# The last eighteen gathers of a PEER layer wait for a nearer value product

## The chip, the cores and the metric

The kernel runs on one Trainium2 chip, on all 8 NeuronCores at once. Each core runs the same program on its own 64 tokens. No core talks to another, but they read the same weights and the same table from the chip's memory. The metric is the device time of the slowest core, in microseconds (us).

## What is computed

A decoder block on 512 tokens of width 1024: a combined projection, a retention branch and a convolution branch, a gated merge and then a PEER feed-forward layer. The PEER layer is what the change touches:

```python
q = (hf @ w_query).reshape(t, PEER_HEADS, 2, PEER_HALF)
scores = einsum('thpd,hpnd->thpn', q, sub_keys)
s1, i1 = top_k(scores[:, :, 0], 16)
s2, i2 = top_k(scores[:, :, 1], 16)
best, pos = top_k(s1[..., :, None] + s2[..., None, :], 16)
e1, e2 = i1 at pos // 16, i2 at pos % 16
experts = e1 * 128 + e2
gates = softmax(best)
u = u_tab[experts]       
a = gelu(einsum('td,tkd->tk', hb, u)) * gates
out = einsum('tk,tkd->td', a, v_tab[experts])
```

Each of 8 heads picks 16 experts for a token, so 128 rows of u and 128 of v. The tables u and v have 16384 rows of 1024 float32 numbers each. The result is x + out, followed by a final RMSNorm.

## The kernel before

**Tiling.** A core has 64 tokens with 128 experts each: 8192 pairs of rows, in 64 tiles of 128. The host has put the tables side by side, so one row of `table` is 2048 numbers (8 KB): the u row, then the v row. A tile is thus 1 MB, fetched by one indirect DMA that GpSimd issues (line 844). It goes into one of 8 slots of `rows` (`G_SLOTS = 8`, tile g in slot g % 8).

**What happens to a tile g.** TensorE spreads the tokens' normalised rows over the tile's 128 partitions (job `("BC", g)`, line 626). VectorE multiplies this with the u half and sums along the row (line 1173), which gives 128 dot products. ScalarE takes gelu of them (line 786), VectorE multiplies by the gates into `wide_w` (line 1186), and TensorE adds the weighted v half into the accumulating PSUM bank: job `("V", g)`, 8 matmuls of line 635. We call this the value product of tile g. It is the last reader of the tile's slot.

**Batches.** Gelu, gates and value products run on pairs of tiles, (0, 1), (2, 3) and so on to (58, 59), and on single tiles for the last four (`SINGLES = 4`). TensorE's order of jobs is a list that is written out, `JOBS`; every job ends with an increment of the one semaphore `pe_done`, so `done(engine, job)` is a wait for `pe_done` to reach the job's position in that list plus 1. A wait for a later job includes all earlier ones.

**GpSimd's loop.** From tile 8 on, each gather waits for the value product of the tile that had its slot, `("V", g - 8)`. The last two tiles, 62 and 63, are fetched in halves: first the u halves of both, then the v halves of both, each 0.5 MB (line 854). The value products of 62 and 63 wait for their v halves alone. Nothing else stands in GpSimd's queue behind the gathers.

**Other transfers.** SyncE loads the weights in blocks of 1 MB. The last of them belong to the fourth part of the query projection and are read after the seventh batch of tiles. Later on only the output goes over another queue.

**The end.** After value product 63, ScalarE squares and sums the result (line 797), TensorE sums over the halves (line 581), and ScalarE and VectorE scale and send the output in two parts of 128 KB (lines 800 to 802, 1214 to 1219, 377).

Of the kernel before, what the change touches and what calls it, by code (L numbers as in the profile page):

```python
# [88 lines left out]
W_SLOTS = 10  # L89
LATE_SLOTS = 8  # L90
G_SLOTS = 8
Z_SLOTS = 8
WARM = (4, 9)
SINGLES = 4
# [40 lines left out]
def last_read(slot):  # L135

    return max((load for load, w in zip(LOADS, LOAD_SLOT) if w == slot), key=JOB_AT.get)
# [26 lines left out]
def build(nc, xw, weights, table, keys, consts, params, rowp, rope, out):  # L164
# [3 lines left out]
    def at(name, shape, kb, dt=F32):  # L168
        return nc.alloc_sbuf_tensor_at(name, shape, dt, offset=base + int(kb * KB))


    rows = at("rows", [P, G_SLOTS, 2, D], 0)
    xr = at("xr", [P, WT, D], 0)
# [38 lines left out]
    def more(name, shape, dt=F32):  # L212
        n = 4
        for s in shape[1:]:
            n *= s
        t = at(name, shape, top[0], dt)
        top[0] += (n + 31) // 32 * 32 / KB
        return t
# [34 lines left out]
    ge = more("ge", [P, TILES])  # L253
    wide_w = more("wide_w", [P, Z_SLOTS, 2, (TOKS // 2 + 1) * NT - 1])
    rdiag = more("rdiag", [P, P])
# [29 lines left out]
    def bc(ap, axis, n):  # L285
        ap = ap.unsqueeze(axis)
        shape = list(ap.shape)
        shape[axis] = n
        return ap.to_broadcast(shape)
# [8 lines left out]
    def sem(name):  # L298
        return ctx.enter_context(nc.semaphore(name))
# [6 lines left out]
    w_in = [sem(f"w_in{i}") for i in range(len(SLOT_KB))]  # L306
    row_in = [sem(f"row_in{i}") for i in range(G_SLOTS)]
    last_v_in = [sem(f"last_v_in{i}") for i in range(2)]
# [22 lines left out]
    def done(eng, job):  # L331

        eng.wait_ge(pe_done, JOB_AT[job] + 1)
# [11 lines left out]
    @block.sync  # L345
    def _(sp):
        def load(i):
            if LOAD_AFTER[i] is not None:
                done(sp, LOAD_AFTER[i])
            sp.dma_start(wslot[LOAD_SLOT[i]][:, :], weights[i]).then_inc(w_in[LOAD_SLOT[i]], 16)  # L350

        def load_x(tt):
            sp.dma_start(xr[:, tt, :], xw[tt * P:(tt + 1) * P, :]).then_inc(x_in[tt], 16)  # L353

        sp.dma_start(xr[:, WT - 1, 0:HD], xw[SEQ - P:SEQ, 0:HD]).then_inc(x_in[WT - 1], 16)
        sp.dma_start(prm[:, :], params).then_inc(prm_in, 16)
        sp.dma_start(wslot[0][:, 0:D], weights[0][:, 0:D]).then_inc(q_left_in, 16)
        sp.dma_start(wslot[0][:, D:], weights[0][:, D:]).then_inc(w_in[0], 16)
        load(1)
        load(2)  # L360
        sp.dma_start(thin_rope[:, :], rope).then_inc(rope_in, 16)
        for tt in range(WT - 1):
            load_x(tt)
        sp.dma_start(cst[:, P:], consts).then_inc(cst_in, 16)
        for i in range(3, 6):
            load(i)
        for i in range(6, FIRST_LOAD["RO"] + 2):
            load(i)
        sp.dma_start(thin_rows[:, :], rowp).then_inc(rowp_in, 16)
        for i in range(FIRST_LOAD["GB"], FIRST_LOAD["QT0"] + 2):  # L370
            load(i)
        done(sp, last_read(W_SLOTS - 1))
        sp.dma_start(wide(keyT[:, :, :]), keys).then_inc(key_in, 16)
        for i in range(FIRST_LOAD["QT1"], len(LOADS)):
            load(i)
        sp.wait_ge(fin_done, 1)
        sp.dma_start(out[:, 0:2 * P], x1[:, 0:2 * P]).then_inc(out_done, 16)
        sp.wait_ge(out_done, 16)

    @block.tensor  # L380
    def _(pe):
# [247 lines left out]
        def add_rows(g):  # L629

            n, slot = g % NT, g % G_SLOTS
            for half in range(2):
                for th in range(2):
                    q = 2 * half + th
                    mm = pe.matmul(psum[q * 32:(q + 1) * 32, ACC, :], wide_w[:, g % Z_SLOTS, th, NT - 1 - n:NT - 1 - n + T // 2],  # L635
                                   rows[:, slot, 1, half * HD:(half + 1) * HD], start=False, stop=(g == TILES - 1))
# [168 lines left out]
    @block.gpsimd  # L805
    def _(pool):
        steps = [0]

        def step(ins):
            ins.then_inc(pool_step, 1)  # L810
            steps[0] += 1
            return steps[0]

        pool.memset(ident, 1.0).then_inc(ident_done, 1)
        pool.wait_ge(ident_done, 1)
        pool.affine_select(ident, ident, [[-1, P]], ALU.is_equal, 0.0, base=0, channel_multiplier=1).then_inc(ident_done, 1)
        pool.memset(wide_w[:, :, :, :], 0.0).then_inc(zero_done, 1)
        pool.memset(mean512[:, :], 1.0 / (CH * P)).then_inc(pair_done, 1)
        pool.wait_ge(ident_done, 2)
        for half in range(2):  # L820
            pool.tensor_tensor(pair[:, half, :], ident[:, 0:T], ident[:, T:], ALU.add).then_inc(pair_done, 1)

        pool.wait_ge(cs_done, 2)
        for j in range(2):
            pool.wait_ge(kraw_done, j + 1)
            for w in range(2):
                n = step(pool.tensor_tensor(ktmp[:, 2 * j + w, :], kraw[:, j, :], cs[:, w, :], ALU.mult))  # L827
        pool.wait_ge(pool_step, n)
        pool.tensor_tensor(krot[:, 0, :], ktmp[:, 0, :], ktmp[:, 3, :], ALU.subtract).then_inc(krot_done, 1)
        pool.tensor_tensor(krot[:, 1, :], ktmp[:, 1, :], ktmp[:, 2, :], ALU.add).then_inc(krot_done, 1)  # L830

        pool.wait_ge(cst_in, 16)
        done(pool, last_read(LATE_SLOTS))
        pool.wait_ge(pair_done, 3)
        for q in range(2 * TOKS):
            tq = q % TOKS
            pool.tensor_copy(sel[:, :, q * RANKS:(q + 1) * RANKS], bc(pair[:, 0, tq * NT:(tq + 1) * NT], 2, RANKS)).then_inc(sel_done, 1)  # L837

        for g in range(TILES - 2):
            if g % NT == 0:  # L840
                pool.wait_ge(idx_done, g // NT + 1)
            if g >= G_SLOTS:
                done(pool, ("V", g - G_SLOTS))
            pool.indirect_dma_start(rows[:, g % G_SLOTS, :, :].rearrange("p a d -> p (a d)"), None, table,  # L844
                                    bass.IndirectOffsetOnAxis(idx[:, g // SNT, g % SNT:g % SNT + 1], 0)).then_inc(row_in[g % G_SLOTS], 16)

        pool.wait_ge(idx_done, SUBS * STAGES + 1)
        for part in range(2):
            for i in range(2):
                g = TILES - 2 + i  # L850
                if part == 0:
                    done(pool, ("V", g - G_SLOTS))
                arrived = row_in[g % G_SLOTS] if part == 0 else last_v_in[i]
                pool.indirect_dma_start(rows[:, g % G_SLOTS, part, :], None, table.rearrange("n (a d) -> (n a) d", a=2),
                                        bass.IndirectOffsetOnAxis(last_idx[:, i, part:part + 1], 0)).then_inc(arrived, 16)

    @block.vector
    def _(dve):
# [318 lines left out]
        def weigh(k):  # L1177

            g, n = BATCHES[k].start, len(BATCHES[k])
            s = g // SNT  # L1180
            if g >= Z_SLOTS:
                done(dve, ("V", g + n - 1 - Z_SLOTS))
            dve.wait_ge(gelu_done, k + 1)
            dst = wide_w[:, g % Z_SLOTS:g % Z_SLOTS + n, :, NT - 1:NT - 1 + T // 2:NT]
            gates = gm[:, s, g % SNT:g % SNT + n, :].rearrange("p g (h q) -> p g h q", h=2)
# [136 lines left out]
```

## Time and profile before

| | before |
|---|---|
| device time, median of 3 runs | 341.37 us (339.42 to 341.71) |
| the profiled execution's own time | 338.99 us |
| its span on the slowest core (core 6) | 337.2 us |
| spans of the cores | 332.6 to 337.2 us |
| TensorE matmul busy | 264.8 us (79%) |
| VectorE busy | 184.6 us (55%) |
| ScalarE busy | 56.7 us (17%) |
| GpSimd busy | 75.5 us (22%) |
| moved by DMA | 106.89 MB, mean 317 GB/s |
| of it by the gathers' queue | 67.11 MB, 59.2% of 16 engines' span |

The span is the time from the first to the last instruction of one core. Busy shares are averages over stages with different limits; what limits a stage is read from what its engines wait for. Matmul records are pipelined and their ends are modelled. The granted clock is the share of full speed at which TensorE ran, 1.0 standing for 2.4 GHz and 0.5 for 1.2 GHz.

### The profile page before, as it was taken

The page shows a single profiled execution, that of the slowest core. Times are in us where ns is not written, and L with a number is a line of the kernel's source. Part 1 is how long each engine was busy: PE and PEld are TensorE (multiplying, and loading weights), DVE is VectorE, ACT ScalarE, POOL GpSimd, SP SyncE. Part 2 cuts the span into 40 slices and gives each one's busy share as a digit, 9 for nine tenths or more (in the row PEclk, how much of TensorE's full clock was granted, in tenths as well). Part 3 has the DMA queues.
Part 4 walks back from the last instruction along what each step waited for, and adds up shares of the span by engine and source line. Part 5 has one row for each costly group of instructions (what it writes and reads, how often), then busy time and mean ns, then how long its engine had stood idle before and what let it go on. Part 6 is the DMA issues. An engine that isn't in the chain of part 4 may idle for free.

```text
span 337.2 us, 4612 instructions; the slowest of 8 cores (332.6 to 337.2 us)
## 1 busy us (share of the span) xinstructions
PE 264.8 (79%) x1604; PEld 128.7 (38%) x1604; DVE 184.6 (55%) x708; ACT 56.7 (17%) x114; POOL 75.5 (22%) x98
## 2 busy tenths in 40 slices
PE   8999999999999888578785795476676758567692
PEld 7998544588445454222342231121221112121120
DVE  2232699691411177787567864788444434344443
ACT  4142004013320323230014000030000000000003
POOL 2000036000030026222422243222423323222400
PEclk9997989898999999977999799987979698787878
DMA  6999999999999969999999999999999999999991
GB/s 130 347 331 342 329 342 327 335 336 335 327 331 328 327 198 283 324 332 322 348 325 340 347 310 350 336 334 329 324 339 339 342 334 340 333 332 332 335 332 52
DMA packets 16066, 106.89 MB, mean 317 GB/s; under 512 B 1798, under 2 KB 2310, under 8 KB 3756
## 3 DMA queue, kind: packets, MB, share of 16 engines
q0 software_dynamic: 9504, 67.11, 59.2%
q1 hardware_dynamic: 6252, 39.10, 35.5%
q10 hardware_dynamic: 288, 0.39, 0.3%
q8 instruction: 13, 0.21, 0.2%
q14 instruction: 9, 0.07, 0.1%
HBM read 106.33 MB, written 0.26 MB: 316 GB/s over the span
## 4 chain that ended last, share of the span: by engine, by line
DMA 49%; PE 35%; DVE 6%; issue 3%; POOL 3%; SPq 2%; ACT 1%; POOLq 0%; DVEq 0%; ACTq 0%
DMA rows<-table,idx 39%; PE psum L422 9%; DMA wslot<-weights 6%; PE psum L635 5%; DMA rows<-table,last_idx 5%; PE psum L492 4%; PE psum L518 4%; DVE rows L1173 3%; PE psum L437 3%; PE psum L410 3%; PE psum L626 2%; POOL rows L844 2%; PE psum L507 1%; PE psum L543 1%; SPq L353 1%
## 5 line engine op out<-in xcount | busy, mean ns | idle before, releaser
L1173 DVE SCALAR_TENSOR_TENSOR rows<-rows,psum 128x1024 f32<-128x1024 f32 x64 | 78.1, 1221 | 63.2 <-DMA rows<-table,idx 58.8
L626 PE MATMUL psum<-hsplit,sel 64*128 64x512 f32 x256 | 52.1, 495 | 56.3 <-DVEq L872 55.9
L844 POOL DMA_INDIRECT rows<-table,idx x62 | 58.9, 950 | 149.1 <-PE psum L635 115.6
L635 PE MATMUL psum<-rows,wide_w 128*32 128x512 f32 x512 | 79.7, 749 | 2.6 <-DMA rows<-table,last_idx 1.4
L626 PEld LDWEIGHTS psum<-hsplit,sel 64*128 64x128 f32 x256 | 22.4, 212 | 98.2 <-DVEq L872 92.8
L786 ACT ACTIVATE ge<-dots 128x2 f32<-128x2 f32 (+1 forms) x34 | 6.9, 203 | 160.7 <-DVE rows L1173 160.5
L635 PEld LDWEIGHTS psum<-rows,wide_w 128*32 128x32 f32 x512 | 15.5, 128 | 46.1 <-issue 33.3
L942 DVE SCALAR_TENSOR_TENSOR cacc<-cpad,prm,cacc 128x64 f32<-128x64 f32 x120 | 30.3, 331 | 0.1
L410 PE MATMUL psum<-xT,wslot 128*128 128x96 f32 (+1 forms) x160 | 19.9, 289 | 0.5 <-DMA wslot<-weights 0.5
L410 PEld LDWEIGHTS psum<-xT,wslot 128*128 128x128 f32 x160 | 19.8, 206 | 1.3 <-issue 1.3
L422 PE MATMUL psum<-wslot,hT 128*64 128x512 f32 (+1 forms) x96 | 19.5, 557 | 0.0
L827 POOL TENSOR_TENSOR ktmp<-kraw,cs 128x512 f32<-128x512 f32 x4 | 5.2, 1327 | 46.6 <-ACT kraw L685 46.6
L492 PE MATMUL psum<-xT,wslot 128*128 128x512 f32 x32 | 15.3, 640 | 0.0
L422 PE MATMUL psum<-wslot,hnT 128*64 128x256 f32 x128 | 15.1, 383 | 0.1
L1186 DVE TENSOR_TENSOR wide_w<-ge,gm 128x16 f32<-128x16 f32 (+1 forms) x34 | 6.4, 187 | 15.9 <-ACT ge L786 15.9
L518 PE MATMUL psum<-scm,xr 128*128 128x256 f32 x64 | 14.6, 391 | 0.0
L518 PEld LDWEIGHTS psum<-scm,xr 128*128 128x128 f32 x64 | 12.6, 196 | 1.8
L837 POOL CAST sel<-pair 128x64 fp32r<-128x64 f32 x16 | 2.9, 236 | 38.8 <-issue 38.8
L422 PEld LDWEIGHTS psum<-wslot,hnT 128*64 128x64 f32 x128 | 9.1, 137 | 5.7 <-issue 2.0
L422 PEld LDWEIGHTS psum<-wslot,hT 128*64 128x64 f32 x96 | 6.9, 142 | 10.2 <-issue 9.0
L1121 DVE SCALAR_TENSOR_TENSOR picked<-cst,pf,cande 128x54 bf16<-128x54 f32 (+1 forms) x56 | 10.7, 256 | 0.0
L492 PEld LDWEIGHTS psum<-xT,wslot 128*128 128x128 f32 x32 | 6.5, 204 | 8.1 <-issue 8.1
(184 smaller groups left out, 229.1 us busy)
## 6 DMA issues: line engine op xcount, KB each, us to landing
wslot<-weights SPq DMA_DIRECT2D x33, 1024.0 KB, 19.2
xr<-xw SPq DMA_DIRECT2D x3, 512.0 KB, 16.7
wslot<-weights SPq DMA_DIRECT2D x2, 512.0 KB, 8.5
keyT<-keys SPq DMA_DIRECT2D x1, 1024.0 KB, 10.1
rows<-table,idx POOLq DMA_INDIRECT x62, 18.3
xr<-xw SPq DMA_DIRECT2D x1, 256.0 KB, 3.4
xr<-xw ACTq DMA_DIRECT2D x1, 256.0 KB, 3.6
cst<-consts SPq DMA_DIRECT2D x1, 173.0 KB, 17.1
```

The costliest lines, as they stand in the source:

```text
L410: mm = pe.matmul(b[:, t * n:(t + 1) * n], w[:, c, :], rhs[:, c, :], start=(c == 0), stop=(c == DC - 1))
L422: mm = pe.matmul(b[half * T:(half + 1) * T, 0:n], lhs(c), w[:, q, half * n:(half + 1) * n], start=(c == 0), stop=(c == chunks - 1))
L437: mm = pe.matmul(b[half * T:(half + 1) * T, 0:2 * P], lhs(c), w[:, half * HD + piece * 2 * P:half * HD + (piece + 1) * 2 * P], start=(fres ...
L492: mm = pe.matmul(b, w[:, c, :], xT[:, c, :], start=(c == 0), stop=(c == DC - 1))
L518: mm = pe.matmul(b[:, j * H * T:(j + 1) * H * T], xr[:, mt, c * P:(c + 1) * P], scm[:, mt, :], start=(mt == 0), stop=(mt == WT - 1))
L626: mm = pe.matmul(psum[:, BANK["BC", g][half], :], sel[tok, g % NT, :], hsplit[tok, part, :], start=(part == 0), stop=(part == 1))
L635: mm = pe.matmul(psum[q * 32:(q + 1) * 32, ACC, :], wide_w[:, g % Z_SLOTS, th, NT - 1 - n:NT - 1 - n + T // 2], rows[:, slot, 1, half * HD ...
L786: act.activation(ge[:, batch.start:batch.stop], dots[:, batch.start:batch.stop], ACT.Gelu).then_inc(gelu_done, 1)
L844: pool.indirect_dma_start(rows[:, g % G_SLOTS, :, :].rearrange("p a d -> p (a d)"), None, table, bass.IndirectOffsetOnAxis(idx[:, g // SNT ...
L942: ins = dve.scalar_tensor_tensor(cacc[:, ch, :], src, PR("dww", ch * TAPS + k), cacc[:, ch, :], ALU.mult, ALU.add)
L1121: n_k = step(dve.scalar_tensor_tensor(picked[:, k, 0:n], C("iota")[:, 0:n], pf[:, s, k:k + 1], cande[:, s, 0:n], ALU.is_equal, ALU.mult, a ...
L1173: dve.scalar_tensor_tensor(u, u, 1.0, psum[:, b:b + 2, :].rearrange("p b d -> p (b d)"), ALU.mult, ALU.mult, accum_out=dots[:, g:g + 1]).t ...
```

## The change

From tile 46 on, a gather waits for the value product of the tile five back, where it waited for the one eight back. This holds for the whole-tile gathers 46 to 61 and for the first half of 62 and 63: eighteen tiles. The slots, their number and the order of everything else stay as they are.

```diff
 G_SLOTS = 8
+NEAR_FROM, NEAR = 46, 5
 Z_SLOTS = 8
...
             if g >= G_SLOTS:
-                done(pool, ("V", g - G_SLOTS))
+                done(pool, ("V", g - (NEAR if g >= NEAR_FROM else G_SLOTS)))
             pool.indirect_dma_start(rows[:, g % G_SLOTS, :, :].rearrange("p a d -> p (a d)"), None, table,
...
                 if part == 0:
-                    done(pool, ("V", g - G_SLOTS))
+                    done(pool, ("V", g - NEAR))
                 arrived = row_in[g % G_SLOTS] if part == 0 else last_v_in[i]
```

## Rows read from the trace of the kernel before

**Rows 1.** The page's slices: busy tenths of the DMA engines in 40 slices
```profile
DMA  6999999999999969999999999999999999999991
```

**Rows 2.** The page's chain that ended last, shares by line
```profile
DMA rows<-table,idx 39%; PE psum L422 9%; DMA wslot<-weights 6%; PE psum L635 5%; DMA rows<-table,last_idx 5%; PE psum L492 4%; PE psum L518 4%; DVE rows L1173 3%; PE psum L437 3%; PE psum L410 3%; PE psum L626 2%; POOL rows L844 2%; PE psum L507 1%; PE psum L543 1%; SPq L353 1%
```

**Rows 3.** The page's groups: busy us, mean ns | idle before, releaser
```profile
L1173 DVE SCALAR_TENSOR_TENSOR rows<-rows,psum 128x1024 f32<-128x1024 f32 x64 | 78.1, 1221 | 63.2 <-DMA rows<-table,idx 58.8
```

**Rows 4.** Timeline of VectorE, dots of tiles 39, 41, 55, 59: start, us
```profile
256.62 1.22 DVE L1173 SCALAR_TENSOR_TENSOR rows<-rows,psum 128x1024 f32<-128x1024 f32 x1 [1.83 <-DMA rows<-table,idx]
...
262.50 1.22 DVE L1173 SCALAR_TENSOR_TENSOR rows<-rows,psum 128x1024 f32<-128x1024 f32 x1 [1.91 <-DMA rows<-table,idx]
...
306.93 1.22 DVE L1173 SCALAR_TENSOR_TENSOR rows<-rows,psum 128x1024 f32<-128x1024 f32 x1 [2.46 <-DMA rows<-table,idx]
...
319.12 1.22 DVE L1173 SCALAR_TENSOR_TENSOR rows<-rows,psum 128x1024 f32<-128x1024 f32 x1 [1.64 <-DMA rows<-table,idx]
```

**Rows 5.** Timeline of GpSimd: gathers of tiles 46, 48, halves of 62, 63
```profile
259.99 0.94 POOL L844 DMA_INDIRECT rows<-table,idx  x1 [3.99 <-PE psum L635]
...
267.73 0.94 POOL L844 DMA_INDIRECT rows<-table,idx  x1 [5.56 <-PE psum L635]
...
312.16 0.94 POOL L854 DMA_INDIRECT rows<-table,last_idx  x1 [5.29 <-PE psum L635]
...
315.89 0.94 POOL L854 DMA_INDIRECT rows<-table,last_idx  x1 [0.30 <-issue]
```

**Rows 6.** Stretches of 2 us at the end, cores 6 and 7
```profile
core 6: us, PE busy (x) PEld busy (x) DVE busy (x) ACT busy (x) POOL busy (x), PEclk, DMA share, GB/s
324.00:326.00 2.00, 2.00 (x16) 0.56 (x12) 0.36 (x2) 0.00 (x0) 0.00 (x0) 0.81 0.96 336
326.00:328.00 2.00, 1.36 (x12) 0.46 (x12) 1.42 (x4) 0.20 (x1) 0.00 (x0) 1.00 0.95 377
328.00:330.00 2.00, 0.73 (x8) 0.00 (x0) 1.66 (x4) 0.20 (x1) 0.00 (x0) 1.00 0.42 170
330.00:332.00 2.00, 1.83 (x16) 0.32 (x16) 0.72 (x3) 1.40 (x2) 0.00 (x0) 1.00 0.04 16
...
core 7: us, PE busy (x) PEld busy (x) DVE busy (x) ACT busy (x) POOL busy (x), PEclk, DMA share, GB/s
324.00:326.00 2.00, 0.83 (x8) 0.00 (x0) 1.40 (x4) 0.20 (x1) 0.00 (x0) 1.00 0.62 254
326.00:328.00 2.00, 0.96 (x8) 0.16 (x8) 1.16 (x3) 0.96 (x2) 0.00 (x0) 0.88 0.10 41
```

**Rows 7.** The chain that ended last, in order of time: its last transfer
```profile
315.89 15.30 DMA rows<-table,last_idx
...
331.24 1.11 PE psum L635 x8
```

**Rows 8.** The first gather: its issue, and its time from issue to landing
```profile
123.57 1.14 POOL L844 DMA_INDIRECT rows<-table,idx  x1 [24.71 <-DVE idx L1141]
...
DMA to landing us min/median/max: 8.0/8.0/8.0
```

**Rows 9.** DMA issues by line: KB each, median us from issue to landing
```profile
rows<-table,idx POOLq DMA_INDIRECT x62, 18.3
...
out<-x SPq DMA_DIRECT2D x1, 128.0 KB, 1.7
```

**Rows 10.** Stretches of 20 us of core 6 (columns as in rows 6)
```profile
260.00:280.00 20.00, 13.65 (x76) 4.05 (x72) 8.53 (x17) 0.61 (x3) 5.63 (x6) 0.75 0.99 336
280.00:300.00 20.00, 13.26 (x88) 3.67 (x80) 7.99 (x16) 0.61 (x3) 7.51 (x8) 0.90 0.98 338
300.00:320.00 20.00, 14.01 (x72) 4.12 (x72) 8.78 (x16) 0.61 (x3) 5.64 (x6) 0.74 0.99 329
```

**Rows 11.** Timeline of TensorE: value products of 56 and 57, 58 and 59
```profile
315.03 1.92 PE L635 MATMUL psum<-rows,wide_w 128*32 128x512 f32 x16
...
321.13 3.47 PE L635 MATMUL psum<-rows,wide_w 128*32 128x512 f32 x16
```

## The prediction

> **What bounds the kernel now.** I read four views: the page's DMA slices, the chain of work that ended last, the timeline of VectorE, TensorE and GpSimd over the last 80 us, and the table of stretches for the end of all cores. In the slices [rows 1] the reader is to see that the 16 DMA engines are busy at nine tenths or more in every slice from the second to the last but one. The chain [rows 2] says the same: 39% of the span is the whole-row gathers, 5% the four half gathers. VectorE's dot product, the first reader of a landed tile, runs 78.1 us in 64 pieces and sits idle 63.2 us before them, 58.8 of it for a gather [rows 3]. So from the first gather on the kernel goes at the pace of the transfers, and an issue counts only if the DMA engines would run dry without it.
>
> The pace: the dot of tile 39 starts at 256.62 and that of tile 59 at 319.12 (number 63 is the last of 64) [rows 4]: 20 tiles in 62.5 us, 3.13 us per tile. Each of these dots starts as its tile lands.
>
> **The change, part by part.** It adds no instruction and removes none. For tiles 46 to 63, GpSimd waits for the value product of tile g-5 where it waited for g-8. The counter is cumulative, so the slot is free as before; the wait only comes three tiles later, 3 x 3.13 = 9.4 us. Behind the waiting instruction on GpSimd stand only the later gathers. SyncE has nothing left but the output, and it does not wait for GpSimd. What is at stake is the store of gathers that are issued and not yet landed: six tiles shrink to three.
>
> *The stretch of pairs (tiles 47 to 62, eight pairs).* Value products come in pairs. Call T the start of the pair's second dot. GpSimd issues the first gather that waits for the pair at T + 3.37 with TensorE at full clock (256.62 to 259.99), and at T + 5.23 when it runs slow (262.50 to 267.73, and 306.93 to 312.16) [rows 4, 5]. The instruction takes 0.94 us. After the change the gather released by products 2j and 2j+1 is tile 2j+5, and at T the tiles 2j+2, 2j+3 and 2j+4 are still under way: 3 x 3.13 = 9.4 us of work for the engine that is last.
>
> The others are ahead of it. At the end of core 6 the engines' share is 0.95, 0.42 and 0.04 in three stretches of 2 us [rows 6], so the mean engine has work for 2.8 us after 326, to 328.8, while the last packet lands at 331.2 [rows 7]: a lead of 2.4 us. That leaves 9.4 - 2.4 = 7.0 us of cover for the mean engine.
>
> How long after its instruction a gather moves its first byte no row shows directly. The first gather starts at 123.57, takes 1.14 and lands after 8.0 us [rows 8]; 131.6 - 124.7 = 6.9 us hold the start and the transfer. If it had the engines alone the transfer is 3.1 us and the start 3.7; if it shared them evenly with weight loads it is 6.2 and the start 0.6. Weight loads did run then (the DMA digits are full before the first gather), and a 128 KB output transfer on idle engines lands in 1.7 us altogether [rows 9], so I take 0.9 and keep 0.6 to 3.7.
>
> Need against cover: full clock 3.37 + 0.94 + 0.9 = 5.2 us; slow 5.23 + 0.94 + 0.9 = 7.1 us; cover 7.0. The granted clock is 0.75, 0.90 and 0.74 in the three stretches of 20 us [rows 10], mean 0.80; between levels of 1.0 and 0.5 that is 40% of the time at 1.2 GHz, so about 3.2 of the eight pairs are slow. In these the mean engine is just fed, those ahead of it idle for a microsecond or two, and the last one, on which the landing hangs, still has 9.4 - 7.1 = 2.3 us in store. Cost: 8 x 0.1 at most if the mean engine were what counts; I take 0.2 us.
>
> *The end.* The left half of 62 waits for product 57, whose pair of products starts at 315.03 and ends at 316.95; the left half of 63 waits for product 58, half way through the 3.47 us from 321.13, so at about 322.9 [rows 11]. Then three issues follow at 1.24 us each (the four of before end at 315.89 + 0.94 [rows 5]): left 63 at 323.2, right 62 at 324.4, right 63 at 325.7, the last ready to move at 325.7 + 0.94 + 0.9 = 327.5. The last half tile is 1.6 us of transfer. The last engine must start it at 331.2 - 1.6 = 329.6, the mean one at 328.8 - 1.6 = 327.2. The last one does not notice, the mean one waits 0.3 us. Nothing is added to the end.
>
> *What it can give.* The engines that are ahead wait more often, so their lead shrinks. This helps only if the rate they leave is taken up by the last. The rows favour that: core 6 goes at 336 GB/s with a share of 0.96 while core 7's share is 0.62, and at 377 with 0.95 once core 7's share is 0.10; then 170 at 0.42, which is 405 per full set of engines [rows 6]. One engine's pace thus rises as others stop. After 328 core 6 still moves 170 x 2 + 16 x 2 = 372 KB; evenly spread at 340 GB/s that is 1.1 us, so with perfectly even engines the end comes at 329.1 and not 331.2: 2.1 us sooner. The lead is only trimmed, and half the freed rate can go to the neighbour: I take half, 1.0 us. (The Trainium skill, HBM Reference, Specifications (TRN2), says that two cores of a pair share one stack's bandwidth, about 358 GB/s each when both stream and about 425 for one alone. Here it is 336 with both at work and 377 to 405 with the neighbour done [rows 6], the same picture a little lower.)
>
> The sum: -1.0 + 0.2 = -0.8 us. The profiled execution took 338.99 us with a span of 337.2 (1.8 around it) and would go to 338.2; it lies 2.4 under the median of the runs, 341.37, so I forecast 341.37 - 0.8 = 340.6 us.
>
> **Rivals.**
> - *The last engine is slow by itself.* Then the others' waits leave it nothing it can use, and nothing is gained: 341.4 us, 341.6 with the 0.2. For it: the lag has built up in a steady queue, where each engine had work all the time. Against it: the rise to 405. (The Trainium skill, DMA: Bandwidth & Descriptors, says of two of the engines that they are usually slower, with its guess at a port shared with the descriptor rings. By this rule the time stays as it is. No view here names engines.)
> - *The engines run dry (slower).* The place is the first gather of each pair, the price is need minus cover. At a start of 2.0 us the slow pairs fall 1.2 us short: 3.2 x 1.2 = 3.8 us, 345.2 us. At the bound of 3.7 it is 3.2 x 2.9 + 4.8 x 1.0 = 14 us, 355 us. It decides from about 1.9 us of start, where the loss passes 1%. Against it speaks the 1.7 us in which a whole 128 KB transfer starts, moves and reports [rows 9]; for it, that this is another queue. (The Trainium skill, DMA: Bandwidth & Descriptors, Specifications, states about 1 us to the first byte for a transfer issued by GpSimd; by it the sum would be that above.)
> - *Only the end is late.* If product 58 is as late as in the slow pairs, T + 5.23 = 324.35 [rows 4], every later issue slips by 1.15 us and right 63 can move at 328.7, 1.5 us after the mean engine wants it: 341.4 + 1.5 = 342.9 us.
> - *Full evening out:* 341.4 - 2.1 = 339.3 us.
>
> **How the numbers follow.** Partial evening 0.45 (its own range 339.6 to 341.4), no use of the freed rate 0.22, full evening 0.11, a late end 0.10, engines dry 0.12, of which about 0.10 beyond 1%. A measurement of this kernel can tell about 1% (3.4 us) from no change; the three runs shown span 2.3 us, which adds about a microsecond to each edge. The range 338.5 to 343.8 leaves out 0.07 below and 0.12 above. Faster than 337.96 would need more than the full evening out, or a better pairing of cores: 0.05. Slower than 344.8: 0.10. Within 1%: 0.85.
>
> **What would show it.** The gather of tile 46 is issued after product 41, at about 269 (it was 259.99); from there to the end the time from issue to landing falls from about 18.3 us [rows 9] to some 10. Right: the DMA share in 270 to 320 stays 0.97 or more, dots keep 3.1 us apart, and the shares after 326 fall off more steeply. The rival of own pace shows as the same tail with the same end. Wrong: shares of 0.90 or less, with GB/s below 320, in 280 to 320, and dots 3.4 us apart; or full shares until 322 and then a hole, with the last half gather landing more than 4 us after its issue on idle engines.

## The result and the profile after

| | before | after |
|---|---|---|
| median | 341.34 us (31 runs) | 342.89 us (31 runs) |
| ratio after / before | | 1.0049, 95% interval 1.0032 to 1.0067 |
| profiled execution | 338.99 us | 344.94 us |
| slowest span | 337.2 us (core 6) | 343.2 us (core 1) |

The kernel got slower by 1.55 us (342.89 - 341.34), half a per cent. The forecast was 0.8 us faster. The time lies inside the forecast range, but it moved the other way, and the interval of the ratio excludes a gain. In some executions the cores of one die show a lower granted clock and take some per cent longer: the ratios leave these out, and e9 to e12, where nearly every execution was of that kind, are compared by the mean span of cores 4 to 7 in the executions in which these ran undisturbed. The two profiled executions differ by 6.0 us, much more than the medians. By tile 45 the dots already stand at 277.46 on core 1 after and at 275.65 on core 6 before, 1.8 us that the change can't have made. So the profiles are read here for where it happens, and the ratios for how much.

The page's slices of the kernel after, DMA busy tenths and GB/s in 40 slices of 8.6 us:

```profile
DMA  7999999999999949999999999999999999999991
GB/s 176 273 331 336 338 339 335 332 343 332 334 324 323 330 141 276 305 331 333 343 321 340 336 329 336 340 329 316 334 343 334 339 335 306 292 337 320 322 319 53
```

The digits look as in [rows 1]. The rates do not: from the 34th slice on, where the change acts, they are 306, 292, 337, 320, 322 and 319. The stretches of core 1 say it again (columns as in rows 6):

```profile
280.00:300.00 20.00, 15.08 (x82) 4.17 (x84) 7.95 (x15) 0.61 (x3) 5.62 (x6) 0.71 0.96 301
300.00:320.00 20.00, 13.45 (x84) 3.94 (x80) 7.94 (x15) 0.61 (x3) 5.61 (x6) 0.83 0.99 328
```

Before it was 338 and 329 [rows 10]. A share of 0.96 goes with 11% less data: the share of busy DMA engines hides a queue that is nearly empty, and GB/s shows it.

The chain that ended last shows the mechanism. Here it is for the kernel after, in order of time from 277 us (start, us, what), short pieces left out:

```profile
277.46 1.24 DVE rows L1174 x2
...
278.80 1.22 PE psum L627 x3
280.02 1.91 PE psum L636 x8
281.93 0.26 issue
282.19 9.09 DMA rows<-table,idx
...
291.30 1.24 DVE rows L1174 x2
...
296.03 8.00 DMA rows<-table,idx
...
304.05 1.24 DVE rows L1174 x2
...
308.78 8.05 DMA rows<-table,idx
...
316.86 1.24 DVE rows L1174 x2
```

Before, the chain's last transfer hung 15.30 us in the queue [rows 7] and the median gather 18.3 [rows 9]. Now the chain is a closed loop. A pair's second dot (tile 45) starts at 277.46. The dot itself (1.24 us), TensorE's matmuls of line 627, which spread the rows of coming tiles (1.22), and the pair's first value product (line 636, 1.91) bring it to the issue of a gather 4.73 us later. This gather lands after 9.09 us as tile 49, whose dot starts at 291.30. The loop spans four tiles. Its turns take 13.84, 12.75 and 12.81 us (differences of the dots' starts), while four tiles at the transfers' pace take 12.5. Every turn thus loses 0.2 to 1.3 us, and nothing is in store to win it back. The dot now waits for a gather that was just issued, where it waited before for one that had long stood in the queue and came at the transfers' rate.

Over all eight cores, dot 45 to dot 61 takes 49.98 us before and 50.94 after (means of eight differences of the dots' start times): +0.96 us. From dot 61 to the square of the finished sum on ScalarE (line 797, 798 after) it is 7.30 before and 8.52 after: +1.2 us. Dots 15 to 31, where nothing is changed, take 47.34 and 46.94, which shows how far one execution can be trusted. Both the stretch of pairs and the end got longer.

### The profile page after: what moved, and what is told of

The parts are those of the page before. It is cut to its first block, busy times and chain, and to the rows that moved or that the text cites. A ratio compares the mean times of both kernels' runs of the same rounds, so it can differ in the third digit from the quotient of the medians.

```text
span 343.2 us, 4612 instructions; the slowest of 8 cores (334.2 to 343.2 us)
## 1 busy us (share of the span) xinstructions
PE 271.8 (79%) x1604; PEld 129.4 (38%) x1604; DVE 184.1 (54%) x708; ACT 56.7 (17%) x114; POOL 75.5 (22%) x98
## 4 chain that ended last, share of the span: by engine, by line
PE 42%; DMA 37%; DVE 11%; issue 4%; SPq 2%; POOL 2%; ACT 1%; POOLq 0%; DVEq 0%; ACTq 0%
DMA rows<-table,idx 29%; PE psum L423 10%; PE psum L636 7%; DVE rows L1174 6%; DMA wslot<-weights 6%; PE psum L519 4%; PE psum L493 4%; PE psum L627 4%; PE psum L438 4%; PE psum L411 3%; DMA rows<-table,last_idx 2%; POOL rows L845 1%; PE psum L508 1%; PE psum L544 1%; DVE picked L1122 1%
## 5 line engine op out<-in xcount | busy, mean ns | idle before, releaser
L627 PE MATMUL psum<-hsplit,sel 64*128 64x512 f32 x256 | 53.3, 504 | 53.1 <-DVEq L873 51.1
L636 PE MATMUL psum<-rows,wide_w 128*32 128x512 f32 x512 | 83.7, 784 | 2.3 <-DMA rows<-table,last_idx 2.3
L411 PEld LDWEIGHTS psum<-xT,wslot 128*128 128x128 f32 x160 | 19.9, 206 | 3.0 <-issue 2.0
L423 PE MATMUL psum<-wslot,hT 128*64 128x512 f32 (+1 forms) x96 | 18.9, 545 | 0.0
L493 PE MATMUL psum<-xT,wslot 128*128 128x512 f32 x32 | 13.9, 593 | 0.0
L463 PE MATMUL psum<-hs 128*128 128x256 f32 x26 | 7.7, 460 | 1.3 <-DVE hs L875 1.3
## 6 DMA issues: line engine op xcount, KB each, us to landing
keyT<-keys SPq DMA_DIRECT2D x1, 1024.0 KB, 10.4
```

What stands on the lines that cost most here:

```text
L411: mm = pe.matmul(b[:, t * n:(t + 1) * n], w[:, c, :], rhs[:, c, :], start=(c == 0), stop=(c == DC - 1))
L423: mm = pe.matmul(b[half * T:(half + 1) * T, 0:n], lhs(c), w[:, q, half * n:(half + 1) * n], start=(c == 0), stop=(c == chunks - 1))
L463: pe.matmul(psum[:, ACC, 0:H * T], hs[:, 0, 0:P], hs[:, 0, :], start=True, stop=True)
L493: mm = pe.matmul(b, w[:, c, :], xT[:, c, :], start=(c == 0), stop=(c == DC - 1))
L627: mm = pe.matmul(psum[:, BANK["BC", g][half], :], sel[tok, g % NT, :], hsplit[tok, part, :], start=(part == 0), stop=(part == 1))
```

## Experiments

The kernels ran in four groups (e1 to e4, e5 to e8, e9 to e12, e13 to e15), each on a chip of its own beside the kernel before, whose time differs from chip to chip. So only ratios and differences within a group compare. The lengths between dots that follow are means of the eight cores of one profiled execution each.

- **Loop theory:** what counts is the time from a landed tile to the landing of the gather that it releases. If that exceeds the tiles in between at 3.13 us each, every turn loses the difference; if not, nothing is lost.
- **Depth theory:** each tile missing from the queue costs something in itself, in proportion.
- **End theory:** only the late half gathers of tiles 62 and 63 cost.

**The lone gather (e5).** The duration that the prediction had to bound:

```diff
-                done(pool, ("V", g - G_SLOTS))
+                done(pool, ("V", g - (1 if g in (34, 42, 50) else G_SLOTS)))
```

> The kernel before, but gathers 34, 42 and 50 wait for the value product of the tile just before them, so that each is issued into an empty queue. This measures the disputed duration by itself, from the start of the issue to the landing of 1 MB. Prediction's terms: 0.94 us of instruction, 0.9 to the first byte, 2.6 to 3.1 of transfer: 4.4 to 5 us. Loop theory: 6.5 to 8 us. The time as a whole gets some 3 times (release and landing, about 10 us) longer.

The timeline of core 0, GpSimd's issue of gather 34 into an empty queue, and of VectorE, its dot:

```profile
237.23 0.94 POOL L844 DMA_INDIRECT rows<-table,idx  x1 [23.06 <-PE psum L635]
...
244.42 1.22 DVE L1173 SCALAR_TENSOR_TENSOR rows<-rows,psum 128x1024 f32<-128x1024 f32 x1 [9.77 <-DMA rows<-table,idx]
```

On this core a gather with nothing ahead of it is ready 7.19 us after its issue starts; gathers 42 and 50 took 6.81 and 7.31 (dot minus issue for each). Core 0 is not every core, though. The same gather 34 on core 1:

```profile
236.79 0.93 POOL L844 DMA_INDIRECT rows<-table,idx  x1 [24.11 <-PE psum L635]
...
242.60 1.22 DVE L1173 SCALAR_TENSOR_TENSOR rows<-rows,psum 128x1024 f32<-128x1024 f32 x1 [8.85 <-DMA rows<-table,idx]
```

Here it is 5.81 us. All three lone gathers take 5.4 to 5.9 us on cores 1, 3, 5 and 6, and 6.8 to 7.6 us on cores 0, 2, 4 and 7, so one core of each neighbouring pair is the quick one; no run shows why. Seven more gathers follow each lone one at 1.2 us each, so nothing is ahead of it, but something is behind. The stretches of core 0 tell what the time is made of:

```profile
238.00:240.00 2.00, 0.00 (x0) 0.00 (x0) 0.00 (x0) 0.00 (x0) 1.39 (x3) 0.81 0.47 94
240.00:242.00 2.00, 0.00 (x0) 0.00 (x0) 0.00 (x0) 0.00 (x0) 1.59 (x2) 0.81 0.89 295
242.00:244.00 2.00, 0.00 (x0) 0.00 (x0) 0.00 (x0) 0.00 (x0) 1.50 (x2) 0.50 0.96 250
```

The share of 0.47 between 238 and 240 puts the first byte at about 239.1: 1.8 us after the start of the issue, as the prediction had it (0.94 + 0.9). By the packets' own start times the first one moves 1.6 us after the start of the issue on the quick cores and 1.7 to 2.9 on the others. Wrong is what follows: here 5.3 us pass until the dot starts, and 3.8 to 5.5 over all cores, not 3.1. On core 0 the rate climbs slowly (94, 295, 250 GB/s), and the dot has to wait for the last of the 16 engines. The run (a single one) took 364.44 us beside 334.42, so three drained queues cost 10.0 us each.

**The two parts by themselves (e1, e2).**

```diff
 # e1: only gathers 46 to 61 keep the new wait
-                    done(pool, ("V", g - NEAR))
+                    done(pool, ("V", g - G_SLOTS))
 # e2: only the halves of 62 and 63 keep it
-                done(pool, ("V", g - (NEAR if g >= NEAR_FROM else G_SLOTS)))
+                done(pool, ("V", g - G_SLOTS))
```

> Only the whole-tile gathers 46 to 61 wait for the value product five back; the u halves of 62 and 63 wait for eight back again (which here adds nothing beyond the queue order behind 61). Loop theory: the gather that a pair of value products releases needs about 8 us from issue to landing, and with about 4.7 us from the pair's dot to the issue the loop over four tiles takes 12.7 to 13.8 us where four tiles at the transfer pace take 12.5. It predicts most of the loss here: +1.0 to +1.6 us, ratio 1.003 to 1.005. End theory (the loss comes from the late halves of 62 and 63 alone): ratio 1.000.

> Gathers 46 to 61 wait for eight back as in the kernel before; only the u halves of 62 and 63 wait for five back. Loop theory: 0 to +0.5 us, ratio 1.000 to 1.0015. End theory: the whole loss, +1.7 us, ratio 1.005.

e1: 1.0059 (1.0033 to 1.0085). e2: 1.0038 (1.0019 to 1.0057). The end theory falls with e1, which gives the last halves their old wait and still loses it all: dots 45 to 61 take 51.06 us in it and 49.79 in e3 (below, no loss) on the same chip. But the loop theory had missed e2: it gave the end at most 1.0015. The two parts don't add up either, 2.0 + 1.3 us against 1.55 for the whole (2.1 in e14 below). They are not cleanly apart: in e1 the halves stand in GpSimd's queue behind gathers 60 and 61, which are late, and from dot 61 to the square it takes 8.23 us (7.35 in e3). The chain of e2's slowest core shows why the end alone costs:

```profile
308.83 1.24 DVE rows L1174 x2
...
310.17 1.10 PE psum L627 x4
311.26 3.10 PE psum L636 x16
314.36 0.69 PE psum L627 x4
...
315.17 0.94 POOL rows L855
...
319.55 0.93 POOL rows L855
320.48 0.27 issue
320.75 6.44 DMA rows<-table,last_idx
```

The last half gather is issued at 320.75, where only the two halves issued just before are still ahead of it, and it takes 6.44 us. Over the cores of e2 the last half takes 5.4 to 6.7 us, against 5.4 to 7.6 for the lone 1 MB in e5: the time does not halve with the bytes. In the profile after, the four half gathers have a median of 6.8 us from issue to landing; before, the last one took 15.3 [rows 7] but had been issued 9.8 us before dot 61, which starts at 325.66 there:

```profile
rows<-table,last_idx POOLq DMA_INDIRECT x4, 6.8
```

**How far back (e3, e4, e6, e8, e7).** Value product six back instead of five from 46; then five, four and six back from tile 16 on; and five for even, six for odd tiles, which relieves just the first gather of each pair.

```diff
-NEAR_FROM, NEAR = 46, 5
+NEAR_FROM, NEAR = 46, 6     # e3;  e4: 16, 5;  e6: 16, 4;  e8: 16, 6;  e7: 16, 5 and NEAR + g % 2
```

> As the changed kernel, but six back instead of five. Loop theory: one tile more of cover (3.1 us) is more than the loop lacks (0.2 to 1.3 us), so the loss is gone: ratio 0.998 to 1.0005. Depth theory (every gather fewer in the queue slows the transfers in proportion): two thirds of the loss, ratio 1.003. End theory: about 1.002, as the last halves are issued one tile earlier than in the changed kernel.

> Five back from tile 16 on instead of from 46 on: 48 tiles instead of 18. Loop theory: the loss grows with the number of loops, 23 pairs instead of 8; somewhat less than three times, since in the first part the dots are held back by other work: +3 to +5 us, ratio 1.009 to 1.015. End theory: unchanged, ratio 1.005.

> Four back from tile 16 on. Loop theory: the first gather of a pair (now the even tile) is released when only two further tiles and the pair's rest are under way: the loop of pair to pair-after-next spans 4 tiles for the second tile, with release 4.7, second issue 1.24 and 8 us: about 14 us for 12.5, so some 0.75 us per pair over 23 pairs: +15 to +20 us, ratio 1.045 to 1.06. Depth theory in proportion to the gathers taken away (four thirds of five back): ratio 1.015 to 1.02.

> Six back from tile 16 on. Loop theory: no loss, and if holding back the engines that are ahead helps the last one, a gain: ratio 0.996 to 1.001. Depth theory: two thirds of the loss of five back from 16, ratio 1.006 to 1.009.

> From tile 16 on even tiles wait for five back, odd ones for six back; the halves at the end wait for five back. So the first gather of each pair, which had waited for the first value product of the pair, now waits for the second one of the pair before, while the second gather waits as in the changed kernel. Loop theory (only the first gather of a pair is late): most of the loss of five back from 16 is gone, ratio 1.000 to 1.003. Depth theory: ratio 1.008 to 1.012, near five back from 16.

| value product | from 46 | from 16 |
|---|---|---|
| four back | | 1.1055 (1.1002 to 1.1108) |
| five back | 1.0049 (1.0032 to 1.0067) | 1.0257 (1.0227 to 1.0287) |
| even five, odd six | | 1.0141 (1.0121 to 1.0161) |
| six back | 0.9996 (0.9974 to 1.0018) | 1.0094 (1.0066 to 1.0123) |

e3 went as the loop theory has it: one tile more of cover and nothing is lost. e4, e6 and e7 lost more than any theory had said beforehand (e6, whose ratio rests on two runs, twice the loop theory's number), and e7 and e8 came out nearer to the numbers of the depth theory. The four-back chain of core 0 has the loop on every turn:

```profile
283.47 1.24 DVE rows L1174 x2
...
286.84 0.94 POOL rows L845
287.78 0.30 issue
288.08 9.61 DMA rows<-table,idx
...
297.72 1.24 DVE rows L1174 x2
...
301.09 0.94 POOL rows L845
302.02 0.30 issue
302.33 10.62 DMA rows<-table,idx
...
312.97 1.24 DVE rows L1174 x2
```

Four tiles now take 14.25 and 15.25 us instead of 12.5: the pair's second gather waits for the second value product and lands behind the first. Its rates are 283, 265 and 301 GB/s in the three stretches of 20 us from 260. My estimate of 14 us a turn was near the smaller of the two.

For five back from 16, the extra loss is not late in the kernel. Dots 15 to 31 take 51.45 us (mean of eight cores) against 47.34 in the kernel before, while dots 45 to 61 take 50.36. The stretches of e4 (core 2), and below them those of the same core in the kernel before:

```profile
160.00:180.00 20.00, 13.81 (x94) 5.49 (x90) 10.97 (x60) 3.01 (x7) 2.83 (x3) 0.83 0.81 270
180.00:200.00 20.00, 14.58 (x84) 4.75 (x84) 14.49 (x60) 2.03 (x5) 5.62 (x6) 0.83 0.86 281
200.00:220.00 20.00, 13.99 (x72) 4.02 (x72) 10.80 (x36) 0.61 (x3) 5.62 (x6) 0.74 0.99 329
...
160.00:180.00 20.00, 15.29 (x112) 6.36 (x106) 10.61 (x38) 1.34 (x5) 5.61 (x6) 0.91 0.99 334
180.00:200.00 20.00, 14.52 (x88) 5.23 (x86) 16.48 (x87) 3.90 (x8) 5.61 (x6) 0.83 0.99 334
```

Between 160 and 200 us VectorE ranks candidates (60 instructions in 20 us) and TensorE runs the last query projection, so value products come late: GpSimd's longest wait for one is 12.3 us in e4 (6.7 before). The store of gathers is what bridges that, and even six back is not enough there. In e7 the dots 15 to 31 take 49.28 us and the dots 45 to 61 49.62: its loss, too, lies in the part where the release is late, and in the end, where the halves wait for five back (8.47 us from dot 61 to the square, 7.30 before), and not where the queue is equally short but the release punctual. For e8, with 47.91 and 50.56, single profiles don't place the loss as clearly. From these runs alone the depth theory was not excluded.

**The same count, another releaser (e9 to e15).** These runs tell the two theories apart. The wait for the slot stays at eight back, and the nearness is counted in dots. A gather five back then need not wait for gelu, gates and TensorE.

```diff
-                done(pool, ("V", g - (NEAR if g >= NEAR_FROM else G_SLOTS)))
+                done(pool, ("V", g - G_SLOTS))
+            if g >= NEAR_FROM:
+                pool.wait_ge(dot_done, g - NEAR + 1)
```

The halves of 62 and 63 wait in the same way. NEAR_FROM, NEAR is 46, 5 in e10 and e13, 46, 3 in e11, 16, 5 in e12 and 46, 4 in e15; e9 and e14 are the changed kernel itself.

> The changed kernel as it stands, beside the three kernels below on the same chip. Loop theory and the two parts measured one by one: the stretch alone gave 1.0059 and the end alone 1.0038, so together 1.005 to 1.010; the first measurement of it gave 1.0049.

> From tile 46 on a gather waits for the dot of the tile five back, and for the value product eight back (the slot) as before. The number of tiles that it stays behind is five as in the changed kernel, but the wait no longer goes through gelu, gates and the value products at TensorE's granted clock: the issue can come some 1.5 us after the pair's second dot starts instead of 4.7. Loop theory: four tiles of 3.13 us (12.5) against 1.5 + 1.2 + 7.2 = 9.9 us: no stretch is late, no loss, ratio 0.998 to 1.001. Theory that staying five back in itself costs: the same ratio as the changed kernel beside it, about 1.005. If holding the leading engines back gives anything at the end, it shows here as a ratio under 0.998.

> As the one before, but the dot three back. The first dot of a tile g-3 starts when it lands, so the gather is issued at about landing + 1.25 (dot) + 0.3 and lands 7.2 us later: 8.8 us, for three tiles 9.4 us of pace. Loop theory: just fed, 0 to +2 us, ratio 1.000 to 1.006. Theory that fewer tiles in the queue cost in proportion: clearly worse than five back, ratio 1.008 or more. Evening theory: here the lead of the engines is held the tightest, so a gain of up to 1 us (0.997) if it exists at all.

> The dot five back from tile 16 on; beside value products five back from 16, which cost 1.0257. There 5.6 us of 8.6 were lost between the dots of tiles 15 and 31, where VectorE also ranks candidates and the value products come late. Loop theory: with the dot as the releaser the loop is 3 us shorter per pair, but the dots themselves are late in that part, so some loss stays there: ratio 1.001 to 1.008, and none from tile 31 on. Theory of a cost of staying five back in itself: 1.020 or more.

For e9 to e12 there is no ratio, and the mean span of cores 4 to 7 is compared:

| | mean span of cores 4 to 7 | against before |
|---|---|---|
| before (11 runs) | 330.37 us | |
| value product five back, e9 (6) | 331.91 | +1.54 |
| dot five back, e10 (6) | 330.44 | +0.07 |
| dot three back, e11 (8) | 335.22 | +4.85 |
| dot five back from 16, e12 (6) | 331.80 | +1.43 |

The standard errors are 0.2 to 0.3 us, 0.5 for e12. From tile 16 on the dot five back costs 0.4% (1.43 of 330.37), where the value product five back cost 2.6% on its chip (e4); the loop theory had 0.1 to 0.8%. The comparison was made again on another chip:

> The dot five back from tile 46 on, once more, on a chip that may be quieter. On the undisturbed die its four cores took 330.4 us on average, the kernel before 330.4 and the changed kernel 331.9. Loop theory: ratio 0.998 to 1.001. Theory that staying five back costs in itself: that of the changed kernel beside it, 1.004 to 1.006.

> The changed kernel beside the other two on one chip: 1.004 to 1.006 by both theories.

> The dot four back from tile 46 on. Loop theory: the loop is 1.25 (dot) + 0.3 + 7.2 = 8.8 us for an even tile, and up to 10.0 when a second issue queues ahead, against four tiles, 12.5 us: no loss, 0.999 to 1.002, where three back cost 4.8 us on the undisturbed die. Evening theory: engines ahead are held to a lead of some 3.5 us, so up to 0.5 us of gain, 0.998 or more. A theory of cost in proportion to the tiles missing: half way between five and three back, 1.006 to 1.008.

| | ratio | 95% interval |
|---|---|---|
| value product five back (e14) | 1.0064 | 1.0040 to 1.0089 |
| dot five back (e13) | 0.9993 | 0.9972 to 1.0015 |
| dot four back (e15) | 0.9992 | 0.9969 to 1.0015 |

This decides. Five back costs 0.6% when the releaser is a value product and nothing that these runs can tell when it is a dot. The three profiles agree: dots 45 to 61 take 50.83 us in e14, 49.78 in e13 and 49.47 in e15, and from dot 61 to the square it is 8.70, 7.21 and 7.52. The chain of e13, core 2:

```profile
279.80 1.24 DVE rows L1177 x2
...
281.80 13.30 DMA rows<-table,idx
...
295.12 1.24 DVE rows L1177 x2
...
297.13 14.42 DMA rows<-table,idx
...
311.57 1.24 DVE rows L1177 x2
```

The issue comes 2.00 us after the dot starts instead of 4.73, and the gather then lies 13.3 us in the queue: it waits for the transfers' rate again. A dot releases one gather, not a pair of them, so this loop spans five tiles, 15.65 us at the pace, and not the four that were expected; the room is wider than forecast. With the dot three back, core 2 of e11 loops over three tiles (9.4 us):

```profile
275.17 1.24 DVE rows L1177 x2
...
277.17 8.08 DMA rows<-table,idx
...
285.27 1.24 DVE rows L1177 x2
...
287.27 8.31 DMA rows<-table,idx
...
295.61 1.24 DVE rows L1177 x2
```

Its turns take 10.10 and 10.34 us, 0.7 to 0.9 too long. From 2.0 + 8.1 = 10.1 us the threshold lies between three tiles (9.4) and four (12.5), and dot four back costs nothing. A cost in proportion to the missing tiles is excluded: it would put e15 near the middle between e13 and e11. One may also count the gathers that are really under way, by the mean time from issue to dot over tiles 48 to 61: 18.9 us before, 13.6 in e13, 10.4 in e15, 9.6 in e14 and 8.0 in e11. The queue of e15 is nearly as short as that of e14, and yet it costs nothing. What differs in the profiles is how late the latest gathers are: in e14 the first gather of each pair is issued only 8.7 us before its dot and the second 10.4, in e15 both 10.4. The loop theory's own number for e11, 8.8 us a turn, was too low, since it took the 7.2 us of the lone gather and 1.55 to the issue; in the loop it is 8.1 and 2.0.

## Why the prediction missed

- **What bounds the kernel**, the pace of 3.13 us, the place of the new waits: right. On core 1 gather 46 was issued at 270.16, where "about 269" had been forecast, and the queue's time fell from 18 us to 8 to 12.
- **Cover against need in the pairs: the step that failed.** "... and the last one, on which the landing hangs, still has 9.4 - 7.1 = 2.3 us in store. Cost: 8 x 0.1 at most if the mean engine were what counts; I take 0.2 us." The first byte was well placed (0.9 us after the instruction on core 0 in e5, 0.7 to 2.0 over all cores). But the step compared the first byte with the end of the work ahead, as if a tile were landed 3.1 us after its first byte and as if T were the moment at which the engines finish the tile before. An empty queue takes 5.4 to 7.6 us from issue to dot, 3.8 to 5.5 of them after the first byte, and in the loop it is 8.0 to 9.1 from the issue. Counted from landing to landing the sum would have been 4.73 + 8.0 = 12.7 against 12.5, with no store for a late turn. Instead of 0.2 us the term came to 1.0 in the two profiles (dots 45 to 61), and to 2.0 in e1 (0.0059 of 335, interval 1.1 to 2.8), which holds part of the end as well.
- **The end: the same error.** "The last one does not notice, the mean one waits 0.3 us. Nothing is added to the end." e2 puts it at 0.0038 x 335 = 1.3 us (0.6 to 1.9). The issue was placed rightly: 325.7 had been forecast, where dot 61 of the kernel before starts at 325.66, and on core 1 the last half gather was issued at 329.61, with dot 61 at 329.88. But what counts from there is about 6.8 us, and not 0.94 + 0.9 + 1.6. The rival that only the end is late named 342.9 us, the measured median, by luck: it had the last issue slip by 1.15 us, which it did not, and the end was one of two things that happened.
- **The gain of 1.0 us did not come.** That the leading engines would be held back is right: the time between the first and the last of a tile's 16 completion counts fell from 4.0 us to 1.8 (means over tiles 48 to 63 of the cores with complete records). With the dot four back it fell to 2.7 without any loss, and still the ratio is 0.9992 (0.9969 to 1.0015). No gain is seen, but one below 1.0 us can't be ruled out by this interval. No run had even engines without a loss of another kind, so what the full evening out would give, 2.1 us by the prediction, isn't measured. Whether the last engine is slow by itself or the freed rate goes to the neighbour core isn't settled; no run separates the two.
- **The rivals.** "The engines run dry" had the right place and a chance of 0.12, with too high a threshold: it was said to decide from 1.9 us to the first byte, but 0.9 was enough, because what follows the first byte was missing from its price. Of the signs of being wrong, the fall of GB/s under 320 came (301), and so did a last half gather that lands more than 4 us after its issue (about 6.8); a share of 0.90 or less and dots 3.4 us apart did not: the share stayed at 0.96, and the dots are 3.18 us apart on average (50.94 over 16 tiles).
- (The Trainium skill, DMA: Bandwidth & Descriptors, Specifications: about 1 us to the first byte of a transfer issued by GpSimd. The trace of e5 agrees on the quick cores, 0.7 us after the instruction; on the others it is up to 2.0. Its section "Why a DMA increments its semaphore by 16 and not by 1" says that only the full count means landed; here the last of the 16 counts came 1.8 to 4.0 us behind the first.)

## What to carry to other kernels

When a prefetch is made shallower, write the loop down: from the start of the consumer that releases the slot to the issue, and from the issue to the start of the consumer of that very transfer. The second part is best taken from a nearly empty queue inside the loop: a lone gather gave 5.4 to 7.6 us here and the loop 8.0 to 9.1. Compare the sum with the number of tiles in between times the pace. If the sum is smaller, the wait is free; if it is larger, every turn pays the difference, and an average excess of a quarter of a microsecond a turn already shows (0.96 us over four turns). A near wait is better hung on the earliest event that says what is meant (here the dot) than on one that goes through three more engines. Judge a nearly empty queue by GB/s; its busy share still reads 0.96.

## What was not expected of the hardware

- A gather of 1 MB into an empty queue is ready 5.4 to 5.9 us after its issue starts on one core of each pair and 6.8 to 7.6 on the other (e5). The last half tile, 0.5 MB behind other half tiles, needs 5.4 to 6.7 us in e2: the time does not go with the bytes.
- The DMA share stays high when the queue is thin: 0.96 at 301 GB/s here, 0.98 at 338 before [rows 10].
- The spread between the first and the last of a tile's 16 completion counts shrinks with the time that a gather spends between issue and dot: 4.0 us at 18.9 us before, 3.5 at 13.6 (e13), 2.7 at 10.4 (e15), 1.8 at about 9.6 in the changed kernel, 1.3 at 8.0 (e11). In none of these kernels did a smaller spread bring a measured gain.
